# The attention's value product from high and low halves in three passes, and an earlier x load in the projection

**Profile.** The page is one execution under the profiler, slowest core; times in us unless marked ns, Lnnn a source line. Parts: engine busy times, 40 slices in busy tenths (PEclk is TensorE's granted clock), DMA queues, the critical chain, the costliest instruction groups (busy, mean ns, idle before and its releaser), DMA issues. The chain is left out here.

```text
span 2076.0 us, 27000 instructions
## 1 busy us (share of the span) xinstructions
PE 1865.4 (90%) x8674; PEld 1447.5 (70%) x8674; DVE 1284.9 (62%) x2171; ACT 693.5 (33%) x1106; POOL 484.6 (23%) x540
## 2 busy tenths in 40 slices
PE   2899999997999999999996999972999999999980
PEld 2677777764666666666664788862899999999960
DVE  5687878956876876876875656545244444444444
ACT  3544443314344434434433332320222222222214
POOL 0131313102211211211211111100234343434320
PEclk9999999997999999999998899985899999999995
DMA  7656555530000000000002444414599999999958
GB/s 271 196 151 178 150 171 153 143 95 0 6 9 6 10 5 6 10 5 6 10 5 95 173 143 147 152 72 146 190 272 275 271 273 274 274 274 273 276 112 325
DMA packets 213570, 290.81 MB, mean 140 GB/s; under 512 B 23829, under 2 KB 167408, under 8 KB 213242
## 3 DMA queue, kind: packets, MB, share of 16 engines
q1 hardware_dynamic: 190906, 220.60, 32.2%
q0 software_dynamic: 20224, 69.22, 13.3%
q10 hardware_dynamic: 2368, 0.17, 0.1%
HBM read 229.13 MB, written 60.82 MB: 140 GB/s over the span
## 5 line engine op out<-in xcount | busy, mean ns | idle before, releaser
L895 PE MATMUL tbank<-probs,VV 128*128 128x512 f32 (+3 forms) x640 | 292.1, 537 | 1.2 <-ACT probs L1109 1.2
L1109 ACT ACTIVATE probs<-tbank 128x512 f32<-128x512 f32 (+1 forms) x320 | 170.2, 532 | 248.1 <-PE tbank L866 243.1
L977 DVE TENSOR_REDUCE cmax<-tbank 128x1 f32<-128x512 f32 (+2 forms) x340 | 204.2, 601 | 73.6 <-PE tbank L820 67.4
L377 PE MATMUL pbank<-hhi,wslhi 128*128 128x512 f32 x512 | 208.8, 408 | 12.2 <-DVE wsllo L428 11.2
L1850 DVE TENSOR_SCALAR xTe<-ebank,modcol 128x256 f32<-128x256 f32 (+1 forms) x128 | 53.7, 473 | 263.1 <-PE ebank L1770 138.8
L864 PE MATMUL tbank<-Qhi,Khi 97*128 97x512 f32 (+2 forms) x321 | 212.4, 662 | 0.0
L377 PE MATMUL pbank<-hhi,wsllo 128*128 128x512 f32 x512 | 202.3, 395 | 0.0
L377 PE MATMUL pbank<-hlo,wslhi 128*128 128x512 f32 x512 | 202.1, 395 | 0.0
L1135 POOL TENSOR_SCALAR diag<-cst,nmax 128x128 fp32r<-128x128 f32 x138 | 84.1, 610 | 490.9 <-DVE nmax L980 490.6
L1792 PE MATMUL ebank<-xTe,wg 128*128 128x192 f32 x1024 | 174.7, 330 | 3.1 <-DVE ahi L1878 1.8
L1792 PEld LDWEIGHTS ebank<-xTe,wg 128*128 128x128 f32 x1024 | 170.8, 193 | 7.9 <-DVE ahi L1878 2.1
(11 more groups left out here) (271 smaller groups left out, 3487.7 us busy)
## 6 DMA issues: line engine op xcount, KB each, us to landing
wg<-in_w_exp_gate SPq DMA_DIRECT2D x32, 1024.0 KB, 5.7
wu<-in_w_exp_up SPq DMA_DIRECT2D x32, 1024.0 KB, 9.4
wd<-in_w_exp_down SPq DMA_DIRECT2D x32, 1024.0 KB, 7.6
wraw<-in_w_in SPq DMA_DIRECT2D x60, 512.0 KB, 4.1
wmod<-in_w_ada POOLq DMA_DIRECT2D x64, 256.0 KB, 3.4
wada<-in_w_ada SPq DMA_DIRECT2D x2, 4096.0 KB, 20.1
xt<-in_x SPq DMA_DIRECT2D x4, 2048.0 KB, 12.4
mixed<-mix_dram SPq DMA_DIRECT2D x16, 512.0 KB, 4.3
```

The costliest lines, as they stand in the source:

```text
L377: ins = pe.matmul(out, w[:, S % 3, k], h[:, n % 2, k], start=k == 0 and j == 0, stop=k == KD - 1 and j == 2)
L895: ins = pe.matmul(out, VV[:, kt, 2 * b:2 * b + 2].rearrange("p c d -> p (c d)"), step_of(probs, m), start=kt == 0, stop=last)
L977: W(ve.tensor_reduce(cmax[:, i % 2, n:n + 1], plain[:, chunk % 2, 0:w], AX.X, ALU.max), plain_read)
L1109: A(act.activation(step_of(probs, m), scores[:, m % 2, j * P:512], ACT.Exp), exp_done)
```

**Old kernel.**

| | before |
|---|---|
| median of three runs | 2076.04 us (2073.07 to 2079.74) |
| the profiled execution's own time | 2077.84 us |
| its span in the trace | 2076.0 us |
| PE busy | 1865.4 us (90%) |
| DVE busy | 1284.9 us (62%) |
| ACT busy | 693.5 us (33%) |
| POOL busy | 484.6 us (23%) |
| value products, PE, 640 instructions | 292.1 us, 537 ns each |
| exponentials, ACT, 320 instructions | 170.2 us, 532 ns each |
| mean granted TensorE clock | 0.947 |

**Reference program.**

```
h = modulate(rms_norm(x, norm1_g), sh1, sc1)          # x: 2048 x 1024, f32
proj = h @ w_in                                       # 1024 x 1952
q_c, kv_c, k_r, u, b_gate, c_gate = split(proj)
q = (rms_norm(q_c) @ w_uq).reshape(B, S, 8, 64 + 32)
kv = rms_norm(kv_c)
k_nope, v = kv @ w_uk, kv @ w_uv                      # per head 64 and 64
...
for each block of 128 queries and each of 8 heads:
    s = (q_nope . k_nope + rope(q_rope) . rope(k_r)) / sqrt(96)
    s = where(k_chunk <= q_chunk, s, -1e30)           # chunks of 64 frames
    p = softmax(s)
    out = p @ v
```

**Patch.** In the attention, V is kept as a high (`VVhi`) and a low half (`VVlo`), both f32r. ScalarE computes each exponential twice: rounded to f32r (`phi`), and in f32 (`probs`, in the memory of `KR`, free by then); GpSimd subtracts them to `plo`. The f32 value product of a step becomes three f32r products: high by high and low V by high p at once, and high V by low p two steps later (`LAG`), with four buffers of each (`RING`). VectorE takes the diagonals of maxima from GpSimd and the low half of V; the ones and zeros beside V are written by ScalarE ahead of the steps. In the projection, the load of a group's x is issued as soon as the previous x has been transposed, and ScalarE copies the slice's result out before it squares the next x.

```diff
@@ -297,13 +297,17 @@
                 src = T[name].rearrange("l p n -> p (l n)")
                 sp.dma_start(w[:, 0:HEADS * NOPE], src).then_inc(ld_up, 16)
                 sp.dma_start(w[:, HEADS * NOPE:], src[:, 0:more * NOPE]).then_inc(ld_up, 16)
+            def load_x(n):
+                sp.wait_ge(turned, KD * n)
+                sp.dma_start(xt[:], x_in[:, n]).then_inc(ld_x, 16)
+
+            load_x(1)
             for n in range(NG):
                 for s in range(SLICES):
                     if n * SLICES + s + 4 < NG * SLICES:
                         load_slice(n * SLICES + s + 4)
-                    if s == 0 and n + 1 < NG:
-                        sp.wait_ge(turned, KD * (n + 1))
-                        sp.dma_start(xt[:], x_in[:, n + 1]).then_inc(ld_x, 16)
+                    if s == TURN_AFTER + KD - 1 and n + 2 < NG:
+                        load_x(n + 2)
                     if s in (9, 12, 15):
                         store(n, s // 3 - 3)
                     if s == 2 and n:
@@ -654,13 +658,13 @@
                     if s == 0:
                         evacuate(n, "q0", qn[:, 0, at(n)], 0)
                     if s == 1:
+                        evacuate(n, "q1", qn[:, 1, at(n)], 1)
                         squares(n + 1, (0, 1))
-                        evacuate(n, "q1", qn[:, 1, at(n)], 1)
                     if s == 2:
                         act.wait_ge(angle_ready, n + 1)
                         A(act.activation(cs[:, at(n)], cs[:, at(n)], ACT.Sin), sines_done)
+                        evacuate(n, "kv", kvn[:, at(n)], 2)
                         squares(n + 1, (2, 3))
-                        evacuate(n, "kv", kvn[:, at(n)], 2)
                     if s == 3:
                         root_x(n + 1)
                     if s in (4, 7, 10, 13):
@@ -696,14 +700,16 @@
 
 
 V_PARTS = NT // 4
-V_AT = [(1, STEPS_HEAD - NT + 4 * (v + 1)) if v < V_PARTS - 1 else (0, 1) for v in range(V_PARTS)]
+LAG = 2
+RING = 4
+V_AT = [(1, STEPS_HEAD - NT + 4 * (v + 1) + LAG) if v < V_PARTS - 1 else (0, LAG + 1) for v in range(V_PARTS)]
 V_EARLY = V_PARTS - 1
 
 V_EARLY_AFTER, V_EARLY_BANK = (1, 2, 5), (0, 1, 4)
 
 
 DIVIDE_AT = {m: (g, r) for g, steps in ((GROUPS - 1, (6, 7, 8, 10)), (0, (12, 13, 14, 16)),
-                                        (1, (18, 19, 20, 22)), (2, (28, 29, 30, 31)))
+                                        (1, (18, 19, 20, 22)), (2, (29, 30, 32, 33)))
              for r, m in enumerate(steps)}
 
 
@@ -721,10 +727,9 @@
         Qhi, Qlo = sb("Qhi", [P, 2, S], F32R), sb("Qlo", [P, 2, S], F32R)
         Khi, Klo = sb("Khi", [P, 2, S], F32R), sb("Klo", [P, 2, S], F32R)
 
-        VV = sb("VV", [P, NT, 4, VD])
-
-
-        probs = sb("probs", [P, 4 * 512])
+        VVhi, VVlo = sb("VVhi", [P, NT, 4, VD], F32R), sb("VVlo", [P, NT, 4, VD], F32R)
+        phi, plo = sb("phi", [P, RING, 512], F32R), sb("plo", [P, RING, 512], F32R)
+        probs = KR[:].rearrange("p (r n) -> p r n", r=RING)
         qf, turned_q = sb("qf", [P, 2, 512]), sb("turned_q", [P, 512])
         diag, onesr = sb("diag", [P, 2, 512], F32R), sb("onesr", [P, P], F32R)
         rs, on = sb("rs", [VD, 512]), sb("on", [VD, 2, 512])
...
@@ -759,9 +765,7 @@
 
         def step_of(ap, m):
 
-            if m == STEPS_HEAD - 1:
-                return ap[:, 3 * 512:3 * 512 + P]
-            return ap[:, m % 3 * 512 + first_tile(*STEP_OF[m]) * P:(m % 3 + 1) * 512]
+            return ap[:, m % RING, first_tile(*STEP_OF[m]) * P:]
 
         def chunk_at(m):
 
@@ -777,8 +781,8 @@
                 sp.dma_start(qf[QKD:QKD + 1 + GQ, k], T["consts"][QKD:QKD + 1 + GQ, C_ROWS + k * 512:C_ROWS + (k + 1) * 512]
                              ).then_inc(ld_rows, 16)
             sp.sem_inc(stored[0], 16)
-            sp.sem_inc(out_done, 1)
             sp.sem_inc(divided, 2)
+            sp.sem_inc(plo_done, RING)
 
             for s in st["done_sems"]:
                 sp.sem_clear(s)
@@ -870,10 +874,24 @@
             pe.wait_ge(made_dve, 8)
             pe.wait_ge(qlo_done, 4)
             pe.wait_ge(rope_rest, 1)
-            pe.wait_ge(filled, 2)
-            pe.wait_ge(v_copied, V_EARLY)
+            pe.wait_ge(filled, 7)
+            pe.wait_ge(v_lowered, V_EARLY)
             for m in range(LEAD):
                 score(m, 0, 0)
+            def heads_values(v, kt, b):
+                return v[:, kt, 2 * b:2 * b + 2].rearrange("p c d -> p (c d)")
+
+            def value_low(m, b, first):
+
+                g, kt = STEP_OF[m]
+                last = kt == GQ * (g + 1) - 1
+                pe.wait_ge(plo_done, first + (m + 1 + RING))
+                ins = pe.matmul(outp[:, g % 2, first_tile(g, kt) * P:512], heads_values(VVhi, kt, b),
+                                step_of(plo, m), start=False, stop=last)
+                if last:
+                    ins.then_inc(out_done, 1)
+
+            pe.matmul(outp[:, 1].rearrange("p (a n) -> p a n", n=VD), onesr[:], VVhi[:, 0:512 // VD, 1], start=True, stop=False)
             with pe.Fori(0, HEADS // 2) as hp:
                 for b in range(2):
                     head = hp * 2 + b
@@ -881,21 +899,17 @@
 
                     def value(m):
                         g, kt = STEP_OF[m]
-                        pe.wait_ge(exp_done, hp * 2 * STEPS_HEAD + (b * STEPS_HEAD + m + 1))
+                        pe.wait_ge(phi_done, hp * 2 * STEPS_HEAD + (b * STEPS_HEAD + m + 1))
                         if kt == 0:
                             pe.wait_ge(out_free, head * GROUPS + g)
                         if b == 0 and m == 0:
-                            pe.wait_ge(v_copied, hp * V_PARTS + V_EARLY)
+                            pe.wait_ge(v_lowered, hp * V_PARTS + V_EARLY)
                         if b == 0 and (g, kt) == (GROUPS - 1, 4 * V_EARLY):
-                            pe.wait_ge(v_copied, hp * V_PARTS + V_PARTS)
-                        j = first_tile(g, kt)
-                        out = outp[:, g % 2, j * P:512]
-                        last = kt == GQ * (g + 1) - 1
-
-                        ins = pe.matmul(out, VV[:, kt, 2 * b:2 * b + 2].rearrange("p c d -> p (c d)"),
-                                        step_of(probs, m), start=kt == 0, stop=last)
-                        if last:
-                            ins.then_inc(out_done, 1)
+                            pe.wait_ge(v_lowered, hp * V_PARTS + V_PARTS)
+                        out = outp[:, g % 2, first_tile(g, kt) * P:512]
+                        pe.matmul(out, heads_values(VVhi, kt, b), step_of(phi, m), start=kt == 0, stop=False)
+                        pe.matmul(out, heads_values(VVlo, kt, b), step_of(phi, m), start=False, stop=False)
+
 
                     for m in range(STEPS_HEAD):
                         if m + LEAD < STEPS_HEAD:
@@ -910,13 +924,15 @@
                         plain_scores(chunk, 1 - b if ahead else b, hp * 2 * STEPS_HEAD + (b * STEPS_HEAD + AHEAD + m))
                         if m in PART_AT:
                             c = PART_AT[m]
+                            if b == 0 and c == 1:
+                                pe.wait_ge(v_lowered, hp * V_PARTS + V_PARTS)
                             if c == 0:
                                 pe.wait_ge(weights_ready, nxt + 1)
 
                                 if b == 0:
                                     pe.wait_ge(rows_act, 16)
                                     pe.wait_ge(rope_rest, 2)
-                                    pe.wait_ge(v_copied, hp * V_PARTS + V_PARTS)
+                                    pe.wait_ge(v_lowered, hp * V_PARTS + V_EARLY)
                                 else:
                                     pe.wait_ge(made_dve, nxt * 8)
                             else:
@@ -926,13 +942,21 @@
                             v = V_AT.index((b, m))
                             if v == 0:
                                 pe.wait_ge(made_dve, nxt * 8 + 8)
+                            elif v == V_PARTS - 1:
+                                pe.wait_ge(made_dve, nxt * 8 + 1)
                             else:
-                                pe.wait_ge(v_copied, hp * V_PARTS + (v if b == 0 else V_PARTS + v))
+                                pe.wait_ge(v_lowered, hp * V_PARTS + (V_PARTS + v))
                             make_values(v, hp + b)
                         value(m)
+                        if m >= LAG:
+                            value_low(m - LAG, b, hp * 2 * STEPS_HEAD + b * STEPS_HEAD)
+                        else:
+                            value_low(m - LAG + STEPS_HEAD, 1 - b, hp * 2 * STEPS_HEAD + (b - 1) * STEPS_HEAD)
                         if m in SPREAD_AT:
                             g, ahead = SPREAD_AT[m]
                             spread_maxima(g, nxt if ahead else head)
+            for m in range(STEPS_HEAD - LAG, STEPS_HEAD):
+                value_low(m, 1, (HEADS - 1) * STEPS_HEAD)
 
         @block.vector
         def _(ve):
@@ -977,8 +1001,16 @@
```

(65 more changed lines are left out.)

**After the run.** Run time went up by 3.1%.

The change makes the kernel slower: 2141.86 us in the median (2138.69 to 2144.89), ratio 1.031 with a 95% interval of 1.029 to 1.034. It was forecast at 2042 us, with 2022 to 2074 as its range. The medians here are of four executions of each kernel, and so the one of before is not the median of three given above.

A forecast was written before the change was run, and what follows sets the result against it. TensorE was taken to set the attention's pace: 42 us saved, less 12 for VectorE and 4 for the start, gives 26; with 8 from the projection, 34 us. Forecast 2042 us, 8 chances in 10 for 2022 to 2074.

The forecast's parts named there:

- The value product gets shorter: Attention steps: three f32r passes at 0.70 us replace about 0.88, saving 0.175 us per full step, 42 us for eight heads.
- What TensorE saves is saved in the end: Attention: TensorE sets the pace, so its savings hold as long as no other engine becomes later; 42 us before deductions.
- VectorE at 85%, in bursts: Attention: 16 small diagonals a head bring VectorE near 85%, against one step of slack on plain products; 12 us taken back.
- The way to the other side: Attention: VectorE and GpSimd slow one another, 1.27 us grows to 2.0 and over, GpSimd sets steps; 2108 us, slower 0.15.
- the second exponential fits beside TensorE: Attention: ScalarE's second exponential adds 0.60 us in a full step of about 1.65, beside TensorE, and fits.
- The start of the attention: Ahead of the first step: fills and subtractions lie in a serial chain and cost about 4 us.
- The projection: Late stretch of a group: earlier x lets VectorE enter with less behind it; 8 of some 20 us lost, its work stays.

**Why the prediction was wrong.**

**The main cause.** The change fills GpSimd with subtractions on SBUF (320 of them, 1.13 us each) and at the same time moves 138 small multiplications, the diagonals of the row maxima, from GpSimd to VectorE. These multiplications go from SBUF to SBUF, and they wait while GpSimd works on SBUF: they take 0.91 us in the mean, up to 4.3 us, instead of 0.29. Everything behind them on VectorE comes late, and TensorE stands still for 78.5 us of the attention's steps, where it stood still for 2.9: about 32 us because the two banks of plain products have not been read, 35 us because VectorE has not finished its part of the next head's keys and queries, and 13 us for ScalarE's exponentials. TensorE's work does not get shorter in exchange: it is busy for 614.1 us after 611.6, at a granted clock of 0.96 after 1.00; over 692.6 us the lower clock alone is worth an estimated 28 us, against the 38 that the three passes should save. Two runs show it from both sides. With GpSimd's subtraction cut to a quarter of its width and all else as in the change, the kernel took 2081.0 instead of 2141.9 us; with the subtraction in full and the diagonals on ScalarE it took 2073.7. The diagonals on VectorE with GpSimd nearly idle took 2082.4 us, only 5 us over the kernel before. And with both undone, short subtractions and the diagonals back on GpSimd, the kernel took 2057.6 us, as much as with the projection's part alone (2057.9): of the 84 us that the attention's part costs, 61 go with the length of GpSimd's operation and the other 23 with the diagonals, taken in this order. What part of these 23 is the diagonals' own time and what part their remaining wait stays open.

**"The value product gets shorter": right, and of the size that was said.** The forecast took 0.175 us for each full step, from 0.88 us for the f32 product against 0.70 for three f32r passes. Measured are 0.86 and 0.70, so 0.16 us; with the narrower steps as they were forecast, which is an estimate, that is 4.8 us a head and 38 us in all, where 42 were said.

**"What TensorE saves is saved in the end": this step failed.** The forecast read that TensorE set the pace of the steps and took the other engines by their busy time alone: VectorE at 85%, in bursts, for a loss of 12 us. The durations that it used for VectorE came from a trace in which GpSimd worked for 117 of 614 us of the steps; with the change it works for 395 of 693. Of VectorE's 145 us more, the diagonals are 125 us over the whole kernel, and only 40 of these are their own work (138 times 0.29). The share itself came out as said, 86% of the steps (597.5 of 692.6 us), but that is luck: it has the waiting in it, and the stretch is 78 us longer instead of shorter. The term was not only mis-sized: it had an operation's duration as a constant, when it depends on what the neighbour does. In place of a saving of 30 us, the steps lost 78.

**The way to the other side: the right pair of engines, the wrong victim.** It said that VectorE and GpSimd would slow one another, but worked it out as GpSimd's operation growing from 1.27 to 2.0 us. GpSimd's hardly grew: its subtraction of 512 columns took 1.30 us in the mean (up to 1.82, that one begun just after a sum of VectorE with two inputs in SBUF), and GpSimd still sat idle for 315 us, nearly all of it until ScalarE had the next exponential. VectorE's grew, by up to 4 us at a time, and VectorE has little room to be late before TensorE stops, since the plain products had one step of slack. Its 2108 us lay under the 2141.9 measured, and it was given a chance of 0.15. The Trainium skill (SBUF — State Buffer, Who interferes with whom) has the rule by which this pair could have been read: `tensor_scalar` on VectorE can enter a mode in which it contends with GpSimd for the port pair that the two share, a `tensor_tensor` with both inputs in SBUF contends with GpSimd's reads, and on this chip `tensor_reduce` never contends. The traces agree operation by operation: the diagonals (`tensor_scalar`, SBUF to SBUF) went from 0.29 to 0.91 us, the division's product (two SBUF inputs) from 0.68 to 1.15, the maxima (`tensor_reduce`) stayed at 0.67 to 0.68 for 512 columns.

**What the rest of the saving became.** With GpSimd's operations short and the diagonals back on it, the steps still took 610.2 us, against 615.1 with the projection's part alone; so 5 of the 38 us are kept. The stretch of steps of these two kernels, with the f32 product first:

```profile
486.10:1101.20 615.10, 611.76 (x2260) 385.94 (x2261) 452.71 (x895) 255.77 (x468) 117.29 (x159) 1.00 0.03 7
```

```profile
489.40:1099.60 610.20, 590.03 (x2570) 443.62 (x2571) 459.30 (x906) 385.12 (x785) 256.60 (x477) 0.97 0.03 8
```

TensorE is idle for 20.2 instead of 3.3 us, and the granted clock is 0.97 instead of 1.00, which at 610 us is about 18 us, an estimate: together with the 17 us more of idle time 35 us, about what is missing. Its waits in this kernel (us in total, times, longest):

```profile
PE tbank L910 <- ACT phi L1152: 13.4, 12, 2.6
PE tbank L814 <- DVE Klo L980: 7.6, 4, 1.9
```

So nearly all of it lies in a few places. Four waits of 1.9 us, one in each pair of heads, are before values of the next pair, which wait until VectorE has read the first of the next head's keys. Four waits of 2.4 to 2.6 us are at the start of each pair, where ScalarE loads its table of functions again; eight more for an exponential are of 0.4 us each. At the table load the chain is, in the kernel with three passes:

```profile
799.51 0.34 PE L824 MATMUL tbank<-Khi,Qhi 96*128 96x384 f32 x1
800.08 1.28 ACT L1152 ACT_TABLE_LOAD   x1 [2.12 <-issue]
801.38 0.60 ACT L1152 ACTIVATE phi<-tbank 128x512 fp32r<-128x512 f32 x1
...
802.20 0.79 PE L910 MATMUL tbank<-phi,VVhi 128*128 128x512 f32 x1 [2.36 <-ACT phi L1152]
802.79 0.63 PE L911 MATMUL tbank<-phi,VVlo 128*128 128x512 f32 x1
```

TensorE waits for 2.36 us, and then works at half the pace: the ends of the two value passes lie 0.43 us apart (802.99 to 803.42) instead of 0.23. The granted clock of the stretch is 0.50, the lower of its two levels, 1.2 GHz:

```profile
802.20:805.50 3.30, 3.30 (x12) 3.01 (x12) 2.06 (x8) 1.71 (x6) 1.68 (x4) 0.50 0.01 2
```

In the kernel before, TensorE waited at the first of the four loads alone, for 1.2 us. Why the load now begins later was not tested; a second exponential of less than half the length did not bring the time back (2085.5 against 2081.0 us, both with short subtractions and the diagonals on VectorE). So the forecast that the second exponential fits beside TensorE holds as far as these runs can tell.

**The start of the attention: right.** 4 us were forecast for the fills and subtractions ahead of the first exponential; the traces show 3.4 (47.0 to 50.4 us, from the projection's last load of a high half of weights to the first exponential).

**The projection: right in kind, too small.** 8 us were forecast, with the argument that VectorE's work in the late stretch of a group stays. By itself the projection's part gave 20.6 us (2078.5 to 2057.9), of which the trace has 16.9 in the projection; in the trace of the full change it is 16. In the late stretches of the second and third group, where the kernel before kept TensorE busy for 46.28 and 46.23 of 50 us at a clock of 0.93, it is now busy for all 50 at 1.00, with VectorE as loaded as before (44.38 against 44.98 of 50). So VectorE's work in that stretch was no limit. Between 100 and 400 us TensorE is idle for 3.8 us instead of 13.4, and the clock of 1.00 instead of 0.93 in two stretches of 50 us gives back 7 us more, an estimate; together 16.6. The forecast had counted idle time alone and nothing for the clock. ScalarE's waits for x fell from 32.9 us in three to 10.1 us in one; that VectorE, which needs its squares, therefore enters the late stretch with less behind it fits this, but was not tested by itself.

In sum, forecast against the trace: projection -8 and -16, start +4 and +3, steps -30 and +78. The projection's miss of 8 us goes the other way; what turned the forecast round is the steps.

**What to carry to other kernels.**

Before work is moved to GpSimd, list VectorE's operations of the kinds that grew here, multiplications and copies from SBUF to SBUF and operations with two inputs in SBUF, and price each with GpSimd's operations in front of it, and not by its duration in a trace where GpSimd was idle. Moving such operations from GpSimd to VectorE and giving GpSimd long SBUF work in the same change is a costly pairing; the diagonals on ScalarE, or short operations on GpSimd, took 68 and 61 us off it here. A busy share says little about an engine that others wait for with one buffer of slack: count how long its longest single operation may become against that slack.

**What the runs showed of the hardware.**

An operation of VectorE can be held for longer than the one operation of GpSimd that it met. A diagonal begun during one of them ended 4.3 us later, after three more had run back to back, while alone it takes 0.29 us; 12 of the 138 took 2.7 us or more. It does not have to outlast the whole row, though: a fourth subtraction followed the three without a gap (643.22 us), and the diagonal ended at 643.34. GpSimd's operations hardly got longer in turn: its low half of the queries took 1.27 us in the mean before and 1.285 after. Not every operation of VectorE from SBUF to SBUF waits: the reciprocal took 0.945 us before and 0.944 after, and the small reduction to one column 0.16 in both.
